# Attention layer with its four transposes moved from TensorE to DMA transposes

**Profiler page.** One profiled execution on the slowest core, in us unless ns is written; L12 is line 12 of the kernel. 1 busy time (PEld: TensorE's weight loads), 2 busy tenths in 40 slices (PEclk: granted clock), 3 DMA queues, 4 the chain that ended last, 5 costly groups with the idle time before them and its releaser, 6 DMA issues.

```text
span 838.7 us, 14338 instructions; the slowest of 8 cores (832.9 to 838.7 us)
## 1 busy us (share of the span) xinstructions
PE 771.4 (92%) x4708; PEld 379.1 (45%) x4708; DVE 477.4 (57%) x759; ACT 379.0 (45%) x665; POOL 187.6 (22%) x284
## 2 busy tenths in 40 slices
PE   2799999999999999999999998899999998999973
PEld 1434454444445555554444443344444444444431
DVE  3545428999645555551321233567777777767763
ACT  2354245566773333330211122455665655556661
POOL 2223011113324444331212111111111111121111
PEclk9899999999999999999999999899999999999986
DMA  8935264000002654147774302000000001000011
GB/s 202 246 126 90 44 104 73 1 0 1 1 1 33 101 95 77 26 147 211 212 126 79 54 0 50 2 2 26 27 26 27 26 26 52 27 26 26 27 51 50
DMA packets 16263, 52.83 MB, mean 63 GB/s; under 512 B 2352, under 2 KB 2864, under 8 KB 16192
## 3 DMA queue, kind: packets, MB, share of 16 engines
q0 software_dynamic: 7120, 22.94, 17.0%
q1 hardware_dynamic: 9072, 28.99, 10.3%
HBM read 66.41 MB, written 8.39 MB: 89 GB/s over the span
## 4 chain that ended last, share of the span: by engine, by line
PE 84%; DVE 9%; issue 3%; ACT 2%; DMA 1%; DVEq 0%; POOL 0%; SPq 0%; ACTq 0%; POOLq 0%
PE ps L142 81%; DVE HT L168 3%; PE ps L145 3%; DVE HB L168 2%; DVE PTG L157 1%; DVE SA L157 1%; ACT ORAW L152 1%; DMA X<-xb 1%; ACT PTG L148 1%; DVE OB L168 0%; DVEq L131 0%; ACT JUNK L148 0%; DVE OB L157 0%; ACT SQ L148 0%; DVE ORAW L157 0%
## 5 line engine op out<-in xcount | busy, mean ns | idle before, releaser
L142 PE MATMUL ps<-HT,WUG 128*128 128x512 bf16 (+1 forms) x640 | 130.6, 358 | 0.0
L148 ACT ACTIVATE PTG<-ps 128x1024 bf16<-128x1024 f32 x96 | 96.1, 1025 | 22.7 <-PE ps L142 22.7
L142 PE MATMUL ps<-HT,WBG 128*128 128x512 bf16 (+1 forms) x320 | 77.8, 393 | 10.1 <-DVE HT L168 9.0
L142 PEld LDWEIGHTS ps<-HT,WUG 128*128 128x128 bf16 x640 | 61.0, 98 | 54.4
L157 DVE TENSOR_TENSOR X<-ps,X 128x512 f32<-128x512 f32 x36 | 24.8, 692 | 87.3 <-PE ps L142 64.6
L164 POOL TENSOR_SCALAR ST<-ST 128x1 f32<-128x1 f32 x52 | 15.2, 293 | 262.1 <-ACT JUNK L148 261.3
L142 PE MATMUL ps<-WO0A,YA 128*128 128x512 bf16 x288 | 68.0, 379 | 0.0
L142 PE MATMUL ps<-WO0B,YB 128*128 128x512 bf16 x288 | 68.0, 379 | 0.0
L148 ACT ACTIVATE JUNK<-X 128x1024 bf16<-128x1024 f32 x18 | 19.0, 1057 | 107.1 <-DVE X L157 107.1
L157 POOL TENSOR_TENSOR M<-M,UC 128x512 f32<-128x512 f32 (+1 forms) x40 | 46.3, 1157 | 82.2 <-DVE M L168 69.0
L142 PE MATMUL ps<-W1o,YT 128*128 128x512 bf16 x256 | 63.1, 392 | 1.4 <-DVE YT L154 1.2
(11 more groups left out here) (112 smaller groups left out, 1184.5 us busy)
## 6 DMA issues: line engine op xcount, KB each, us to landing
X<-xp SPq DMA_DIRECT2D x18, 512.0 KB, 7.6
XS<-xa SPq DMA_DIRECT2D x16, 512.0 KB, 7.0
out<-OB SPq DMA_DIRECT2D x16, 512.0 KB, 2.6
WUG<-wug POOLq DMA_DIRECT2D x8, 512.0 KB, 7.5
WBG<-wbg POOLq DMA_DIRECT2D x8, 256.0 KB, 6.3
WXT<-wxt POOLq DMA_DIRECT2D x4, 512.0 KB, 12.7
WV<-wv POOLq DMA_DIRECT2D x4, 512.0 KB, 6.0
WO0A<-wo POOLq DMA_DIRECT2D x4, 512.0 KB, 11.4
```

Of the source, the lines that this page charges most:

```text
L142: self.op('pe', lambda e: e.matmul(out, lhsT, rhs, start=start, stop=stop), reads, writes, signal)
L148: self.op('act', lambda e: e.activation(out=out, in_=in_, func=func, **kw), reads, writes)
```

**Timings so far.**

- time, median of 3 runs: 839.12 us (837.49 to 839.28)
- the profiled execution's own time: 840.99 us
- its span, slowest core: 838.7 us
- TensorE matmul busy: 771.4 us, 92%
- VectorE, ScalarE, GpSimd busy: 477.4, 379.0, 187.6 us
- TensorE, VectorE, ScalarE busy in 640 to 690 us (attention loop): 47.41, 35.37, 30.59 us of 50
- share of the DMA engines in the same stretch, granted clock: 0.06, 1.00
- one pass of the attention loop (the chain's pieces at 619.49 and 638.28 us): 18.79 us

**Task.**

```python
h = rms_norm(x, norm_1)
z = h @ w_in_1
q, k, v, gate = jnp.split(z, [C_WIDTH, C_WIDTH + KV_WIDTH, C_WIDTH + 2 * KV_WIDTH], axis=-1)
q = partial_rope(q.reshape(bn, s, N_HEADS, HEAD_DIM), pos)      # 16 heads of 64
k = partial_rope(k.reshape(bn, s, N_KV_HEADS, HEAD_DIM), pos)   # 4 heads of 64
v = v.reshape(bn, s, N_KV_HEADS, HEAD_DIM)
y = windowed_gqa(q, k, v, sink_1) * jax.nn.silu(gate)           # |i-j| <= 128: three blocks of 128
x = x + y @ w_out_1
...
return rms_norm(x, final_norm)
```

**Modification.** The identity, the PSUM transposes and their copies go. In their place SyncE's queue issues one DMA transpose from SBUF to SBUF each. PSUM bank 7 becomes a third projection bank. The statements of the prologue and of the loop stand in another order: the y transpose is issued at the head of the pass, k's right after the first half of q, the norm (`b_h`) and its transpose some steps earlier, and the last norm of a tile (`b_fin`) later.

```diff
--- before.py
+++ after.py
@@ -102,6 +102,15 @@
             if k in self.lastw and self.lastw[k][0] == sk:
                 self.lastw[k] = me
 
+    def dma_t(self, out, in_, reads, writes, sem):
+        waits = self._waits('sp', reads, writes)
+        sk = 'D:' + sem
+        self.sem(sk)
+        self.dcount[sk] = self.dcount.get(sk, 0) + 16
+        me = (sk, self.dcount[sk])
+        self.prog['sp'].append((waits, lambda e: e.dma_start_transpose(out=out, in_=in_), me))
+        self._record(me, reads, writes)
+
     def alias(self, new, old):
         m = {}
         for k in old:
@@ -140,9 +149,6 @@
         if signal is None:
             signal = stop
         self.op('pe', lambda e: e.matmul(out, lhsT, rhs, start=start, stop=stop), reads, writes, signal)
-
-    def tr(self, out, in_, ident, reads, writes, signal=True):
-        self.op('pe', lambda e: e.transpose(out, in_, ident), list(reads) + ['ident'], writes, signal)
 
     def act(self, out, in_, func, reads, writes, **kw):
         self.op('act', lambda e: e.activation(out=out, in_=in_, func=func, **kw), reads, writes)
@@ -228,7 +234,6 @@
         return Region(nc, b + skip, (n if size is None else skip + size) - skip)
 
     C = region('C')
-    IDENT = C.at("IDENT", [128, 128], BF16)
     IDF = C.at("IDF", [128, 128], F32)
     ONES = C.at("ONES", [128, 128], F32)
     MHALF = C.at("MHALF", [128, 4], F32)
@@ -244,7 +249,6 @@
 
     PS = nc.alloc_psum_tensor("ps", [128, 8, 512], F32)
     PB = [PS[:, i, :] for i in range(8)]
-    PT = PS[:, 7, :].bitcast(BF16).rearrange("p (c q) -> p c q", c=8)
     rr = {'pb': 0, 'st': 0, 'n': 8}
 
     def next_pb():
@@ -461,7 +465,6 @@
     n_bc(0)
     for kc in range(8):
         n_h(0, kc)
-    S.copy('dve', IDENT[:], IDF[:], ['idf'], ['ident'])
     S.wait_all('pool', ['xs1_1'])
     for c in range(4, 8):
         load_wbg(c)
@@ -733,11 +736,11 @@
     S.act(ESK[:], ESK[:], AF.Exp, ['esk'], ['esk'])
     S.ts('dve', ESK[:], ESK[:], 2.0, None, ALU.mult, None, ['esk'], ['esk'])
     ring = {'sc': 0, 'pr': 0}
-    BANK_PO, BANK_PT = 4, 7
+    BANK_PO = 4
     b_st = {}
 
     def proj_bank():
-        i = 5 + ring['pr'] % 2
+        i = 5 + ring['pr'] % 3
         ring['pr'] += 1
         return PB[i], f'pb{i}'
 
@@ -750,10 +753,7 @@
 
     def b_htr(T):
         HTt, htk = HT1[T % 2], f'ht1{T % 2}'
-        pt, ptk = PT, f'pb{BANK_PT}'
-        for c in range(8):
-            S.tr(pt[:, c, :], HB1[:, c * 128:(c + 1) * 128], IDENT[:], ['hb1'], [ptk], signal=(c == 7))
-        S.copy('dve', HTt[:, :, :], pt[:, :, :], [ptk], [htk])
+        S.dma_t(HTt[:, :, :], HB1[:, :], ['hb1'], [htk], 't' + htk)
 
     def b_proj(T, nm):
         HTt, htk = HT1[T % 2], f'ht1{T % 2}'
@@ -791,18 +791,12 @@
         S.stt(sg[:, gb * 512:(gb + 1) * 512], tg[:], 1.0, p[:, :], ALU.add, ALU.mult, [tgk, pk], [sgk])
 
     def b_ktr(T):
-        pt, ptk = PT, f'pb{BANK_PT}'
-        for ch in range(2):
-            S.tr(pt[:, ch, :], QKB[:, 16 + 2 * ch:18 + 2 * ch, :].rearrange("p h d -> p (h d)"), IDENT[:],
-                 ['qknk', 'qkrk'], [ptk], signal=(ch == 1))
-        S.copy('act', KT[T % 4][:, :, :], pt[:, 0:2, :], [ptk], [f'kt{T % 4}'])
+        S.dma_t(KT[T % 4][:, :, :], QKB[:, 16:20, :].rearrange("p h d -> p (h d)"), ['qknk', 'qkrk'],
+                [f'kt{T % 4}'], f'tkt{T % 4}')
 
     def b_qtr(T):
-        pt, ptk = PT, f'pb{BANK_PT}'
-        for c8 in range(8):
-            S.tr(pt[:, c8, :], QKB[:, 2 * c8:2 * c8 + 2, :].rearrange("p h d -> p (h d)"), IDENT[:],
-                 ['qkn0', 'qkr0', 'qkn1', 'qkr1'], [ptk], signal=(c8 == 7))
-        S.copy('dve', QT[T % 3][:, :, :], pt[:, :, :], [ptk], [f'qt{T % 3}'])
+        S.dma_t(QT[T % 3][:, :, :], QKB[:, 0:16, :].rearrange("p h d -> p (h d)"),
+                ['qkn0', 'qkr0', 'qkn1', 'qkr1'], [f'qt{T % 3}'], f'tqt{T % 3}')
 
     def b_sc(Tq, pr, j):
         qt, qtk = QT[Tq % 3], f'qt{Tq % 3}'
@@ -846,10 +840,7 @@
              sg[:, pr * 512:(pr + 1) * 512].rearrange("p (h d) -> p h d", h=8), ALU.mult, ok + [sgk], [f'y1_{pr}'])
 
     def b_ytr(Tq):
-        pt, ptk = PT, f'pb{BANK_PT}'
-        for c in range(8):
-            S.tr(pt[:, c, :], YB1[:, c * 128:(c + 1) * 128], IDENT[:], [f'y1_{c // 4}'], [ptk], signal=(c == 7))
-        S.copy('dve', YT[:, :, :], pt[:, :, :], [ptk], ['yt'])
+        S.dma_t(YT[:, :, :], YB1[:, :], ['y1_0', 'y1_1'], ['yt'], 'tyt')
 
     def b_out(Tq, nb):
         ob, obk = OB[Tq % 2], f'ob{Tq % 2}'
@@ -883,31 +874,33 @@
     b_htr(2)
     b_h(3)
     out0_tile(17)
-    b_s(17)
     b_ktr(1)
     b_kv(2)
+    b_htr(3)
+    b_s(17)
     b_q(2, 0)
     b_q(2, 1)
+    b_ktr(2)
+    b_h(4)
     out0_tile(18)
-    b_s(18)
     load_late(18)
-    b_ktr(2)
-    b_htr(3)
     b_g(2, 0)
     b_qtr(2)
     b_g(2, 1)
-    b_h(4)
+    b_s(18)
     b_kv(3)
     b_q(3, 0)
+    b_htr(4)
+    b_q(3, 1)
     b_ktr(3)
-    b_q(3, 1)
-    b_htr(4)
     b_g(3, 0)
     b_qtr(3)
     b_g(3, 1)
     for Tq in range(2, 18):
         T2 = Tq + 2
         kv2, own2, prev = T2 <= 18, T2 <= 17, Tq > 2
+        if prev:
+            b_ytr(Tq - 1)
         b_sc(Tq, 0, 1)
         b_sc(Tq, 0, 0)
         if kv2:
@@ -915,34 +908,33 @@
         b_sc(Tq, 0, 2)
         if own2:
             b_q(T2, 0)
-        if prev:
-            b_ytr(Tq - 1)
+        if kv2:
+            b_ktr(T2)
         b_sc(Tq, 1, 1)
         if own2:
             b_q(T2, 1)
         b_sc(Tq, 1, 0)
         b_av(Tq, 0)
-        if Tq > 3:
-            b_fin(Tq - 2)
+        if T2 + 1 <= 18:
+            b_h(T2 + 1)
+        if own2:
+            b_qtr(T2)
         if prev:
             b_out(Tq - 1, 0)
         b_sc(Tq, 1, 2)
+        if T2 + 1 <= 18:
+            b_htr(T2 + 1)
         b_av(Tq, 1)
-        if T2 + 1 <= 18:
-            b_h(T2 + 1)
-        if kv2:
-            b_ktr(T2)
         if prev:
             b_out(Tq - 1, 1)
         b_norm(Tq, 0)
-        if T2 + 1 <= 18:
-            b_htr(T2 + 1)
         if own2:
             b_g(T2, 0)
         b_av(Tq, 2)
         if own2:
-            b_qtr(T2)
             b_g(T2, 1)
+        if Tq > 3:
+            b_fin(Tq - 2)
         b_av(Tq, 3)
         b_norm(Tq, 1)
     b_fin(16)
```

**After the run.** Change in run time: -3.8%.

The changed kernel takes 806.61 us, the median of four runs (805.48 to 809.1), against 838.51 us of the kernel before in the same runs: a ratio of 0.9624, 95% interval 0.9598 to 0.9651, or 31.9 us. In some executions of some kernels the cores of one die run at a lower granted clock and the time is longer; the times and ratios here leave those executions out. The profiled execution has a span of 805.5 us on its slowest core.

A forecast was written before the change was run, and what follows sets the result against it. TensorE was taken to set the pace; 839 us less 52 of transposes and idle time, plus 10 of DMA latency (5 in the passes, 5 in last tile and prologue), gave 797 us, 780 to 860 in 8 cases of 10.

The forecast's parts named there:

- TensorE sets the pace, and at most 52 us can be won: Attention layer: TensorE is the bound; its transposes and the idle time before them are worth at most 52 us, to 787.
- 27 us of transposes: TensorE's transposes: shown as 37.6 us busy, they hold it for 0.72 of that, about 27 us, which goes.
- 24.9 of idle time: TensorE's idle time in front of the transposes, most of it for the normed row block HB: 24.9 us, which goes.
- The idle time in front of the transposes goes: On TensorE: the 24.9 us of waiting in front of transposes, most of it for HB, leaves with them.
- The y transpose is the tight one, 0.3 us a pass: Attention loop: TensorE waits 0.3 us or so for the y transpose in each of 15 passes, 5 us.
- 4 to 5: DMA queue: a transpose of 256 KB takes an estimated 4 to 5 us from issue to landing.
- some 4 us: Each pass: time left for the y transpose, from y complete at 646.07 to its product at 650.66, less 0.5 us.
- Some 5 us in the last tile and the prologue: Last tile, where nothing covers the DMA latency, and prologue: some 5 us lost.
- the 42 of the forecast: Whole kernel: the net gain forecast, 52 us won less 10 us of waits, 839 to 797 us.
- The way to a slower kernel, 6 us of the queue for each transpose: DMA queue: 3.25 serial transposes take 19.5 us a pass and set the pace, about 850 us; slower had chance 0.23.
- The h, q and k transposes have time: Attention loop: the h, q and k transposes have most of half a pass before they are needed.

**Why the forecast was right in direction and 10 us short.**

The kernel is faster because the transposes of h, q, k and y left TensorE, the PSUM bank they shared and VectorE's copies behind it: a pass of the attention loop falls from 18.79 to 16.39 us (pass N is the one with the attention of tile N, of 2 to 17). With plain DMA copies in place of the DMA transposes, and every statement in its old order, the kernel still took 804.08 us against 838.4. Those copies land sooner than the transposes (2.3 us against 3.1), and that kernel has the third bank; how the gain divides between TensorE's time, the bank and VectorE's copies in it was not taken apart. The forecast was 797 us, in a range of 780 to 860; 806.61 was measured.

**TensorE sets the pace, and at most 52 us can be won.** Right within 3 us. With plain copies in place of the transposes, which land in 2.3 us, TensorE runs the loop almost without a wait, at 15.89 us a pass: 13 passes at 2.90 us less are 37.7 us, the loop starts 7.4 us earlier, and its first pass is 4.4 us shorter, 49.5 us together. The forecast had it as 27 us of transposes and 24.9 of idle time. That it came so near is in part luck: with the copies in the old order these three are 34.6, 3.7 and 3.2 us, 41.5 together, and the rest comes from the new order, for which the forecast had no term.

**The idle time in front of the transposes goes.** Right, and the order alone doesn't do it. Moving the norm of the next tile earlier on the kernel before won 5 us (833.99): the 1.29 us in front of the h transpose went, and 0.73 us came up in front of the q transposes, which waited for the same bank to be emptied.

**What the forecast did not have: the bank and the place of the final norm.** It says nothing of the third projection bank. With plain copies in place of the transposes and two projection banks in place of three TensorE waited 0.80 us in a pass for VectorE to finish reading the bank of k and v, and a pass took 16.75 us against 15.89; passes 3 to 15 together took 9.1 us longer. But passes 3 and 4 of that kernel, which have no final norm in VectorE's way at the head of the pass, took 15.89 us with two banks. So in the new order the third bank pays for the later place of the final norm. What two banks cost with the norm at its earlier place was not run.

**The y transpose is the tight one, 0.3 us a pass.** Right in kind and mis-sized: 7.2 us were lost in passes 3 to 15 (213.8 us for them in place of 13 times 15.89, which is 206.6) where 5 were allowed. A common pass loses 0.5 us, of which 0.35 show as idle time. That this is near the forecast's 0.3 is luck, since two errors cancel. The latency was over-estimated, 3.1 us and not 4 to 5. The margin was over-estimated too: the step that took "some 4 us" from the trace of before assumed that y is ready where it was. The change puts the final norm, 1.28 us on VectorE, in front of the softmax division, so that y is complete 4.50 us into the pass and no longer 3.24 (646.07 less 642.83), and the product wants it 7.54 us into the pass (657.86 less the wait of 0.35 and the start at 649.97). That leaves 3.04 us for a transpose that lands in 3.1 and is then waited for. Passes 3 and 4 of the changed kernel show the step as the forecast had it: no final norm stands in front, in pass 4 y is complete after 3.30 us, 4.08 us remain, TensorE doesn't wait, and both take 15.9 us. So the norm's new place puts the latency on the path. This is read from passes of one trace; no kernel with DMA transposes and the norm elsewhere was run.

**Some 5 us in the last tile and the prologue.** This is the term that failed most. From pass 16 on the changed kernel loses 10.4 us (55.4 against 45.0), and the prologue wins (the 7.4 us above). In passes 16 and 17 TensorE has fewer projections left to cover the latency and waits 0.97 and 1.35 us for the y transpose; after the loop nothing covers it, and the last output product comes 8.90 us after TensorE's work before it, where y also waited 1.8 us on SyncE's queue behind a store. TensorE's granted clock from pass 16 to the end is 0.73 over 56.3 us, against 0.75 over 44.8 before (1 is the upper of the two levels, 2.4 GHz), and it falls earlier: the first eight output products of pass 16, after the wait, take 3.57 us, before the change 1.89. What the clock costs of the 10.4 was not taken apart. With plain copies in place of the transposes, putting the last three y transposes back on TensorE won 4.3 us; putting the final norm back at its earlier place shortened the end by 3.4; the 0.8 us between copy and transpose are worth 2.6 there. With the copies and all statements in the old order the end took 47.7 us. So the end's loss is the latency of the queue together with the order, the place of the norm above all. How the two add up with DMA transposes was not run.

The sum as measured: 49.5 less 7.2 less 10.4 is 31.9 us. Against the 42 of the forecast, the ceiling was 2.5 us too high, the passes' waits 2.2 and the end 5.4 too low.

**The way to a slower kernel, 6 us of the queue for each transpose.** It fell: a transpose took 1.2 us of the DMA engines' time and 1.24 us of SyncE's to issue (1.17 for k), so that the four of a pass take 4.9 of its 16.39 us on SyncE's queue. The Trainium skill, Advanced Engine Details and Errata, X-Bar Transpose (TRN2), has transposes as fast as regular DMAs; here they are near but not equal, 3.1 us against 2.3 to land for the same 256 KB.

**The h, q and k transposes have time.** Right: TensorE waits for none of them in the loop. The Trainium skill, DMA: Bandwidth & Descriptors, Rules for kernel authors, says to issue a DMA early and wait late so that its fixed cost overlaps; the trace agrees, with no idle time in front of the q and gate projections and 16.3 us in front of the output projection, whose transpose can't be issued before y is complete.

**What to carry to other kernels.**

Work that leaves the pacing engine for a queue is worth its time on that engine, plus the waits and the buffers that it held together; look which buffer comes free. Then take for each transfer the time from the last write of its source to the first use of its result in the new order, not in the old one, and compare it with the landing time. Look as well at what else the new order moves: here one norm of 1.28 us, moved to the head of the pass on another engine, brought the wait for the transpose and made the freed bank needed. At the end of a loop nothing covers that latency, so that the engine may still be the better place for the last tiles.

**What the runs showed of the hardware that was not expected.**

A DMA transpose of a 128x1024 bf16 block between SBUF tiles lands in 3.1 us and the 128x256 one in 2.3, against 2.3 and 1.8 us for plain copies of the same bytes in the same order. A transpose occupies SyncE's queue for 1.17 (128x256) to 1.24 us (128x1024, medians) to issue, where a store takes 0.34 and a plain copy of y 0.47: the 0.8 us by which y's transpose lands later are as long as its longer issue. It is made of many small packets (60,336 under 512 bytes in the kernel after, 2,352 before), and yet 68 of them cost the DMA engines only about 81 us in all.
